# Feed-forward groups of a hybrid decoder layer: two gate/up tiles of the next group ahead of each down projection, and the last tile in halves

### Which function is being tuned?

```python
D_MODEL, D_FF = 1024, 2816        # per core: 2048 prompt tokens and 128 sample tokens

def rms_norm(x, g):
    xf = x.astype(jnp.float32)
    y = xf * lax.rsqrt(jnp.mean(xf * xf, axis=-1, keepdims=True) + EPS)
    return (y * g.astype(jnp.float32)).astype(x.dtype)

# hybrid_layer: projections, GLA, S5, output projection
...
    x = x + rms_norm(mix, g_post_mix)                     # x1 in the kernel

    h = rms_norm(x, g_pre_ffn)
    f = (jax.nn.silu(h @ w_gate) * (h @ w_up)) @ w_down
    x = x + rms_norm(f, g_post_ffn)
    return x, S, h_re, h_im
```

### What does the change do?

The gate/up tiles 0 and 1 of the next group stand in front of the down projection, in the programs of TensorE and ScalarE; on VectorE their multiplications stand in front of the last output tile of the group, since they overwrite `actT`. The x1 loads of tiles `gfirst + 6` to `gfirst + 9` are issued in front of the group's stores. The norms of the next group's x1 are split into a square and a root at other places, and the transposes move from tiles (6, 10, 14, 18) to (7, 9, 14, 18). The norm and the output of tile 15 move behind the gates of the last group. The last tile is squared, scaled and stored in two halves of 512 columns.

```diff
--- before.py
+++ after.py
@@ -264,12 +264,19 @@
     gfirst = [0, 4, 8, 12, 16]
     TFF = NFF // 2
 
+    AHEAD = 2
+    LASTO = 16
+
+    def norms(gi):
+
+        return ((11, 13), (11, 13), (15, 17), (17, 17)) if gi == 0 else ((3, 5), (4, 5), (8, 11), (10, 11))
+
     def nextgroup(gi):
         return list(range(gfirst[gi + 1], min(gfirst[gi + 1] + 4, 17))) if gi + 1 < len(groups) else []
 
     def spots(gi):
 
-        return (14, 16, 18, 20) if gi == 0 else (6, 10, 14, 18)
+        return (14, 16, 18, 20) if gi == 0 else (7, 9, 14, 18)
 
     def Xv(b):
         X = X5.rearrange("p i r c -> p (i r c)")
@@ -543,13 +550,19 @@
         s.wait_ge(*T.at("mixer_act"))
         s.dma_start(out=gpf_row, in_=g_post_ffn.partition_broadcast(128)).then_inc(*T.up("dma_gpf", ("gpf_row",), by=16))
         for gi, (row0, ng, ydst, yrow0) in enumerate(groups):
-            if gi + 1 < len(groups):
-                for n in range(max(6, gfirst[gi + 1]), min(gfirst[gi + 1] + 4, 17)):
-                    xload(n)
+            for n in range(gfirst[gi] + 6, min(gfirst[gi] + 10, 17)):
+                xload(n)
             for j in range(ng // 128):
                 o = gfirst[gi] + j
                 s.dma_start(out=x1o, in_=x1d[row0 + j * 128:row0 + (j + 1) * 128, :]).then_inc(
                     *T.up("dma_x1o", ("x1o", o), by=16))
+                if o == LASTO:
+                    for half in range(2):
+                        c = slice(512 * half, 512 * half + 512)
+                        s.wait_ge(*T.at("Oh", half))
+                        s.dma_start(out=ydst[yrow0 + j * 128:yrow0 + (j + 1) * 128, c], in_=ot[:, c]).then_inc(
+                            *T.up("dma_y", ("y_out", o), by=16))
+                    continue
                 s.wait_ge(*T.at("O", o))
                 s.dma_start(out=ydst[yrow0 + j * 128:yrow0 + (j + 1) * 128, :], in_=ot).then_inc(
                     *T.up("dma_y", ("y_out", o), by=16))
@@ -922,11 +935,14 @@
         for gi, (row0, ng, ydst, yrow0) in enumerate(groups):
             nt = ng // 128
             nxt = nextgroup(gi)
-            p.wait_ge(*T.at("h2T", gfirst[gi] + nt - 1))
-            for ff in range(TFF if gi == 0 else 0, NFF):
+            for ff in range(TFF if gi == 0 else AHEAD, NFF):
                 gate_up(gi, ff)
                 if nxt and ff in spots(gi):
                     ffn_tr(nxt.pop(0))
+            if gi + 1 < len(groups):
+                p.wait_ge(*T.at("h2T", gfirst[gi + 1] + groups[gi + 1][1] // 128 - 1))
+                for ff in range(AHEAD):
+                    gate_up(gi + 1, ff)
             if gi == 0:
                 p.wait_ge(*T.at("wd"))
             p.wait_ge(*T.at("actT", gi, NFF - 1))
@@ -937,6 +953,8 @@
                     for ff in range(NFF):
                         ins = mm(W[:, half * 512:(half + 1) * 512], lhsT=actT[:, ff, j * 128:(j + 1) * 128],
                                  rhs=wds[ff // 11][:, ff % 11, half * 512:(half + 1) * 512], start=ff == 0, stop=ff == NFF - 1)
+                    if o == LASTO and half == 0:
+                        full(ins, "downh", o)
                 full(ins, "down", o)
 
 
@@ -1248,14 +1266,20 @@
                     *T.up("act_back", ("rsf", f), ("mixer_act",)))
 
 
-        def fnorm(n):
-            X1, s_ = x1r[n % 2], fst[n % 2]
+        def fsquare(n):
             a.wait_ge(*T.at("x1r", n))
             if n >= 2:
                 a.wait_ge(*T.at("ftr", n - 2))
-            seq("act_ffn", actv(fhn[n % 2], X1, AF.Square, accum_out=s_[:, 0:1]))
+            seq("act_ffn", actv(fhn[n % 2], x1r[n % 2], AF.Square, accum_out=fst[n % 2][:, 0:1]))
+
+        def froot(n):
+            s_ = fst[n % 2]
             seq("act_ffn", actv(s_[:, 1:2], s_[:, 0:1], AF.Ln, bias=eps_t, scale=1.0 / D))
             actv(s_[:, 2:3], s_[:, 1:2], AF.Exp, scale=-0.5).then_inc(*T.up("act_ffn", ("frs", n)))
+
+        def fnorm(n):
+            fsquare(n)
+            froot(n)
 
         def gate_silu(gi, ff):
             ng = groups[gi][1]
@@ -1296,6 +1320,27 @@
             a.copy(h2Ts[(n // 4) % 2][:, :, (n % 4) * 128:(n % 4 + 1) * 128], bank("w", "ftr", n).rearrange("p (q t) -> p q t", q=8)).then_inc(
                 *T.up("act_ffn", ("free", "ftr", n), ("h2T", n)))
 
+        def onorm(o):
+            s_ = fst2[o % 2]
+            a.wait_ge(*T.at("full", "down", o))
+            if o >= 1:
+                a.wait_ge(*T.at("y_out", o - 1))
+            seq("act_ffn", actv(ot, bank("o" if o % 2 else "w", "down", o), AF.Square, accum_out=s_[:, 0:1]))
+            seq("act_ffn", actv(s_[:, 1:2], s_[:, 0:1], AF.Ln, bias=eps_t, scale=1.0 / D))
+            actv(s_[:, 2:3], s_[:, 1:2], AF.Exp, scale=-0.5).then_inc(*T.up("act_ffn", ("ors", o)))
+
+        def lastnorm():
+            s_ = fst2[LASTO % 2]
+            a.wait_ge(*T.at("full", "downh", LASTO))
+            W = bank("w", "down", LASTO)
+            a.wait_ge(*T.at("actT", len(groups) - 1, NFF - 1))
+            seq("act_ffn", actv(sgt[0], W[:, 0:512], AF.Square, accum_out=s_[:, 0:1]), ("dsq", 0))
+            seq("act_ffn", actv(s_[:, 1:2], s_[:, 0:1], AF.Identity, bias=eps_t, scale=1.0 / D))
+            a.wait_ge(*T.at("full", "down", LASTO))
+            seq("act_ffn", actv(sgt[1], W[:, 512:1024], AF.Square, accum_out=s_[:, 3:4]), ("dsq", 1))
+            seq("act_ffn", actv(s_[:, 0:1], s_[:, 3:4], AF.Ln, bias=s_[:, 1:2], scale=1.0 / D))
+            actv(s_[:, 2:3], s_[:, 0:1], AF.Exp, scale=-0.5).then_inc(*T.up("act_ffn", ("ors", LASTO)))
+
         a.wait_ge(*T.at("x1_out", 16))
         a.wait_ge(*T.at("x1_out", 15))
         a.wait_ge(*T.at("states_out"))
@@ -1304,26 +1349,26 @@
         for gi, (row0, ng, ydst, yrow0) in enumerate(groups):
             nt = ng // 128
             nxt, sp_ = nextgroup(gi), spots(gi)
-            for ff in range(TFF if gi == 0 else 0, NFF):
+            for ff in range(TFF if gi == 0 else AHEAD, NFF):
                 gate_silu(gi, ff)
-                if ff == (12 if gi == 0 else 2):
-                    for n in nxt[:2]:
-                        fnorm(n)
-                if ff in sp_:
-                    k = sp_.index(ff)
-                    if k < len(nxt):
-                        fevac(nxt[k])
-                    if k + 2 < len(nxt):
-                        fnorm(nxt[k + 2])
-            for j in range(nt):
-                o = gfirst[gi] + j
-                s_ = fst2[o % 2]
-                a.wait_ge(*T.at("full", "down", o))
-                if o >= 1:
-                    a.wait_ge(*T.at("y_out", o - 1))
-                seq("act_ffn", actv(ot, bank("o" if o % 2 else "w", "down", o), AF.Square, accum_out=s_[:, 0:1]))
-                seq("act_ffn", actv(s_[:, 1:2], s_[:, 0:1], AF.Ln, bias=eps_t, scale=1.0 / D))
-                actv(s_[:, 2:3], s_[:, 1:2], AF.Exp, scale=-0.5).then_inc(*T.up("act_ffn", ("ors", o)))
+                if ff in sp_ and sp_.index(ff) < len(nxt):
+                    fevac(nxt[sp_.index(ff)])
+                for k, (fq, fl) in enumerate(norms(gi)):
+                    if ff == fq and k < len(nxt):
+                        fsquare(nxt[k])
+                for k, (fq, fl) in enumerate(norms(gi)):
+                    if ff == fl and k < len(nxt):
+                        froot(nxt[k])
+            if gi + 1 < len(groups):
+                for ff in range(AHEAD):
+                    gate_silu(gi + 1, ff)
+            if ng == 128:
+                onorm(LASTO - 1)
+                lastnorm()
+            else:
+                for j in range(nt):
+                    if gfirst[gi] + j < LASTO - 1:
+                        onorm(gfirst[gi] + j)
 
 
     def dve_prog(v):
@@ -1701,6 +1746,28 @@
                 yield 19 + 3.5 * ff
                 gate_mul(0, ff)
 
+        def out_(o):
+            v.wait_ge(*T.at("ors", o))
+            seq("dve_ffn", stt(ot, bank("o" if o % 2 else "w", "down", o), fst2[o % 2][:, 2:3], gpf_row, ALU.mult, ALU.mult),
+                ("free", "down", o))
+            v.wait_ge(*T.at("x1o", o))
+            tt(ot, ot, x1o, ALU.add).then_inc(*T.up("dve_ffn", ("O", o)))
+
+        def lastout():
+            W, s_ = bank("w", "down", LASTO), fst2[LASTO % 2]
+            v.wait_ge(*T.at("y_out", LASTO - 1))
+            for half in range(2):
+                c = slice(512 * half, 512 * half + 512)
+                v.wait_ge(*T.at("dsq", half))
+                tt(ot[:, c], W[:, c], gpf_row[:, c], ALU.mult).then_inc(*T.up("dve_ffn"))
+            v.wait_ge(*T.at("ors", LASTO))
+            T.after(v, "dve_ffn")
+            v.wait_ge(*T.at("x1o", LASTO))
+            for half in range(2):
+                c = slice(512 * half, 512 * half + 512)
+                stt(ot[:, c], ot[:, c], s_[:, 2:3], x1o[:, c], ALU.mult, ALU.add).then_inc(
+                    *T.up("dve_ffn", ("Oh", half), ("O", LASTO)))
+
         pipeline(FRONT, MIDG, MIDS, BACK, None, TAIL, START, START2)
         v.wait_ge(*T.at("mixer_pe"))
         v.wait_ge(*T.at("x1_out", 16))
```

(28 more changed lines are left out.)

### What did one profiled run look like?

How to read it: one execution, slowest core, us unless ns; L and a number is a source line. 1 busy time by engine, 2 the same in 40 slices (tenths; PEclk the granted TensorE clock), 3 DMA queues, 4 the chain that set the end, 5 groups by cost and what they waited for, 6 DMA issues and landing times.

```text
span 1026.3 us, 18673 instructions; the slowest of 8 cores (1009.4 to 1026.3 us)
## 1 busy us (share of the span) xinstructions
PE 870.2 (85%) x6752; PEld 490.0 (48%) x6752; DVE 523.1 (51%) x883; ACT 487.8 (48%) x855; POOL 79.4 (8%) x149
## 2 busy tenths in 40 slices
PE   0457678898787979874989899999999999999986
PEld 0334455565555656542534444444444444444464
DVE  6666878888887868888123213321232212311131
ACT  5783666767667666546345522541245212311131
POOL 3003111111111111100004000000000000000000
PEclk9975889898998989886889999999999999999999
DMA  8726974383736545196806913200231003100220
GB/s 268 242 61 93 169 158 104 78 169 64 160 90 124 115 87 126 35 245 222 292 36 118 207 51 109 97 1 1 82 126 39 1 1 124 62 1 1 82 83 22
DMA packets 43197, 106.41 MB, mean 104 GB/s; under 512 B 5057, under 2 KB 18514, under 8 KB 41954
## 3 DMA queue, kind: packets, MB, share of 16 engines
q1 hardware_dynamic: 28994, 85.28, 26.1%
q0 software_dynamic: 14112, 19.93, 14.9%
HBM read 102.42 MB, written 34.23 MB: 133 GB/s over the span
## 4 chain that ended last, share of the span: by engine, by line
PE 69%; DVE 10%; ACT 9%; issue 7%; DMA 4%; SPq 0%; ACTq 0%; DVEq 0%
PE bankA L885 14%; PE bankV L885 14%; PE pairW L938 8%; PE pairO L938 7%; PE bankA L626 6%; PE bankV L626 3%; PE pairO L872 3%; PE pairW L872 3%; DMA wst<-w_in 2%; PE bankA L639 2%; DMA x1r<-x_scratch 1%; DVE tp L1597 1%; PE pairW L842 1%; PE pairW L852 1%; DVE X L1601 1%
## 5 line engine op out<-in xcount | busy, mean ns | idle before, releaser
L1691 DVE TENSOR_TENSOR actT<-sgt,bankV 128x512 bf16<-128x512 f32 (+1 forms) x110 | 66.5, 607 | 216.6 <-PE bankV L885 173.4
L1266 ACT ACTIVATE sgt<-bankA 128x512 f32<-128x512 f32 (+1 forms) x110 | 57.5, 533 | 165.0 <-PE bankA L885 153.1
L885 PE MATMUL bankA<-h2T,wgA 128*128 128x512 bf16 (+1 forms) x440 | 91.5, 351 | 7.1 <-ACT sgt L1266 7.1
L626 PE MATMUL bankA<-hT,win 128*128 128x256 bf16 (+3 forms) x648 | 83.4, 291 | 12.6 <-ACT vb L1063 6.2
L885 PE MATMUL bankA<-h2T,wgB 128*128 128x512 bf16 (+1 forms) x440 | 89.9, 347 | 2.9 <-ACT sgt L1266 2.9
L885 PE MATMUL bankV<-h2T,wuA 128*128 128x512 bf16 (+1 forms) x440 | 91.1, 350 | 0.8 <-DVE actT L1691 0.8
L885 PE MATMUL bankV<-h2T,wuB 128*128 128x512 bf16 (+1 forms) x440 | 89.9, 347 | 0.0
L626 PEld LDWEIGHTS bankA<-hT,win 128*128 128x128 bf16 (+1 forms) x648 | 65.2, 107 | 25.6 <-issue 15.0
L885 PEld LDWEIGHTS bankA<-h2T,wgA 128*128 128x128 bf16 x440 | 39.7, 98 | 49.3 <-issue 10.0
L885 PEld LDWEIGHTS bankV<-h2T,wuA 128*128 128x128 bf16 x440 | 40.1, 99 | 43.7 <-issue 3.1
L885 PEld LDWEIGHTS bankV<-h2T,wuB 128*128 128x128 bf16 x440 | 39.8, 98 | 41.5
(11 more groups left out here) (299 smaller groups left out, 1478.1 us busy)
## 6 DMA issues: line engine op xcount, KB each, us to landing
x_scratch<-xf SPq DMA_DIRECT2D x17, 512.0 KB, 4.1
x1r<-x_scratch SPq DMA_DIRECT2D x17, 512.0 KB, 5.7
x1o<-x_scratch SPq DMA_DIRECT2D x17, 512.0 KB, 4.2
wst<-w_in SPq DMA_DIRECT2D x8, 1032.0 KB, 9.0
xt<-xp SPq DMA_DIRECT2D x16, 512.0 KB, 7.2
xf<-xp SPq DMA_DIRECT2D x16, 512.0 KB, 11.9
yp<-ot SPq DMA_DIRECT2D x16, 512.0 KB, 2.9
wg_bf<-w_gate POOLq DMA_DIRECT2D x32, 176.0 KB, 9.9
```

The source lines that it names most:

```text
L626: ins = mm(bk[0:M, o0:o0 + ntb], lhsT=win[:, kt, c0:c0 + M], rhs=hT[:, kt, 0:ntb], start=kt == 0, stop=kt == 7)
L885: ins = mm(bk[:, 0:ng], lhsT=wt[half][:, kt, c0:c0 + 128], rhs=h2T[:, kt, 0:ng], start=kt == 0, stop=kt == 7)
L1266: actv(sgt[ff % 2][:, 0:ng], bank("a", "gate", gi, ff)[:, 0:ng], AF.Silu).then_inc(*T.up("act_ffn", ("free", "gate", gi, ff), ("sgt", gi, ...
L1691: tt(actT[:, ff, 0:ng], sgt[ff % 2][:, 0:ng], bank("v", "up", gi, ff)[:, 0:ng], ALU.mult).then_inc(*T.up("dve_ffn", ("free", "up", gi, ff) ...
```

### How fast was the old version?

| what | value |
|---|---|
| time, median of 3 (lowest to highest) | 1030.54 us (1028.82 to 1031.08) |
| the profiled execution's own time | 1027.88 us |
| its span, slowest core (all cores) | 1026.3 us (1009.4 to 1026.3) |
| TensorE busy | 870.2 us, 85% |
| VectorE busy | 523.1 us, 51% |
| ScalarE busy | 487.8 us, 48% |
| mean granted TensorE clock, slowest core (all cores) | 0.935 (0.935 to 0.952) |

### What was predicted before the run?

The prediction took the feed-forward phase to be bound by TensorE, waiting only at a few seams; 4.2 + 3.4 + 3.2 = 10.8 us off 1030.5 gave about 1019.7 us, range 1016.5 to 1023.0.

### What happened to the run time?

The kernel now needs 1.7% less time.

The changed kernel took 1011.55 us (median of 4, 1010.66 to 1012.8) against 1030.13 us before, a ratio of 0.9834 with a 95% interval of 0.9811 to 0.9858. The forecast was 1019.7 us, with a range from 1016.5 to 1023.0: the direction was right, the gain was 1.7 times the forecast, and the time lies outside the range. In some executions the cores of one die show a lower granted clock (0.84 to 0.85 in place of some 0.94 in one of the unchanged kernel, which took 1116.65 us); these are left out of every number here.

What follows compares the result with a forecast made beforehand.

Steps and rivals of the forecast that it cites:

- The seams: Before the down projections: five waits for the last gated tile, 4.9 us in all; four go, giving back 4.2 us.
- The waits for the gate and up banks: Gate and up matmuls wait 2.6 and 0.8 us for ScalarE's and VectorE's bank reading; all 3.4 us expected to go.
- The clock: In the feed-forward phase, from about 596 us to the end: TensorE's granted clock at nine tenths or more throughout.
- one piece to an x1 load queued behind a store: Part of the 3.4 us of bank waits: hangs on an x1 load queued behind a store, now issued earlier.
- For the narrow group: Start of the last, 128-token group: most of the 3.4 us falls there, ScalarE still at the previous tile's norm.
- The tail: After the last matmul: half the square hidden 0.5, table load gone 1.28, VectorE passes halved 1.4; 3.2 us saved.
- "Nothing else moves.": Rest of the kernel: weights, matmul counts and the mixer stay as before, so no further term.
- The other side: In the mixer: a lower granted clock (0.935 against 0.952, 15 us) could make the time 1034 us; slower given 0.02.

### Why the direction was right and the size was wrong

The main cause of the gain is that TensorE waits less in the feed-forward part, and a smaller part that the tail behind its last matmul is shorter. From the first matmul on the second half of `w_gate` to the end (the stretch), the kernel before took 475.8 and 477.5 us in two traces (mean of eight cores) and the changed one 461.6. Of the mean of 15.0 us, 4.8 are the four seams in front of the down projections, 3.3 a wait for a gate bank in the first group with the slow clock after it (less a new wait of 0.7 to 1.8 us for a norm), 0.9 smaller waits in the groups after it, 2.9 the start of the narrow last group, and 3.2 the tail. Taking one part away at a time agrees in kind: without the tiles ahead the kernel took 1022.1 us, with the norm of tile 15 put back in front of the third gate of the narrow group 1017.4, with the first group's norms at their old places 1015.9 and 1018.9, against 1011.6. With 15.0 us in place of 10.8 the time would already have been below the range; the other 3.6 us are taken up at the end.

**The seams, 4.2 us forecast, 4.8 measured.** The forecast was that the down projection no longer waits for the last gated tile in four of five places, and so it was. The size was read from the idle time in the waits view, 1.05 us each. The issue of the last up matmul ends at 711.51 us and the down projection starts at 712.72, which is 1.2; and the segment of a group without any other wait went from 117.0 to 115.8 us.

**The waits for the gate and up banks, 3.4 us forecast, 7.0 measured.** This is the step that failed. The waits had been read from 590 us on, which leaves out the longest one, near 570 us in the first group: 2.0 to 3.4 us on the eight cores of the first trace and 3.2 to 4.4 in the second. The page had a row for it: the gate matmuls on the second half of `w_gate` idle 2.9 us behind ScalarE, of which the window from 590 us on showed nothing. With the first group's norms put back at their old places the wait was 3.3 to 4.4 us on all cores and the segment grew by 4.4 us.

What caused this wait was in no term of the sum. ScalarE squares x1 tile 6 as soon as its load lands, and it stands still for the load before that. It does so in both kernels: 3.1 to 5.4 us in the two traces before and 4.5 to 5.7 in the changed kernel. What differs is what stands between the square and the next Silu. Before, the root follows at once, and it brings a table load of 1.28 us for itself and another for the Silu behind it (ACT_TABLE_LOAD, which stands wherever ScalarE goes over from Silu to root or back): 4.42 us from the start of the square to the Silu on every core. In the changed kernel the Silu follows the square directly, after 1.35 us. ScalarE before (core 0) and changed (core 2), start us, us, engine, line, operation, count, idle before:

```profile
571.15 1.06 ACT L1256 ACTIVATE fhn<-x1r 128x1024 bf16<-128x1024 f32 x1 [3.97 <-DMA x1r<-x_scratch]
...
572.37 1.28 ACT L1257 ACT_TABLE_LOAD   x1
...
574.27 1.28 ACT L1266 ACT_TABLE_LOAD   x1
575.57 1.08 ACT L1266 ACTIVATE sgt<-bankA 128x512 f32<-128x512 f32 x2
```

```profile
571.62 1.06 ACT L1273 ACTIVATE fhn<-x1r 128x1024 bf16<-128x1024 f32 x1 [4.73 <-DMA x1r<-x_scratch]
...
572.97 0.60 ACT L1290 ACTIVATE sgt<-bankA 128x512 f32<-128x512 f32 x1 [0.20 <-ACT fhn L1273]
```

So most of this part of the gain, an estimated 3.1 us (4.42 less 1.35) of the wait, comes from splitting the norm into a square and a root, with two roots behind one table load. The later place of the square, behind gate tile 15 in place of 14, lets one Silu more pass before ScalarE stands still. No run tried the two apart. Over the whole kernel the table loads fall from 66 to 60, two fewer in each of the first three groups.

**The clock, absent from the forecast.** The forecast had the granted clock at nine tenths or more throughout, from about 596 us on, read from the page of one core, whose clock did not fall there, in slices of 26 us, which average a short fall away. After some of the waits the matmuls ran slower for some 3 us or more. With tile 15's norm early, eight narrow matmuls took 1.06 us in place of 0.61 on six of eight cores, and those segments are 1.6 us longer than on the two others. In the first trace of the kernel before, the clock stayed at 1.00 on core 0 after the wait of 2.88 us and was 0.62 from 570 to 574 us on core 7 after one of 3.43. The segment to the first down projection is 45.9 to 46.3 us on the three cores whose clock fell and 43.1 to 44.0 on the five others. Between 46.3 and 44.0 lie 2.3 us, of which the longer wait (3.43 against 2.88) explains 0.55. On two cores it fell at the start of the narrow group too.

**What frees the bank waits in the groups after the first.** The forecast gave one piece to an x1 load queued behind a store and now issued earlier. That is not what did it: with the loads put back behind the stores, and the norms left at their new places, the stretch was 461.55 us against 461.64. The new places and the split of the norms are enough without the earlier loads. For the narrow group the forecast named the cause rightly, tile 15's norm in ScalarE's way; with it put back TensorE waited 1.6 and 0.8 us again.

**The tail, 3.2 us forecast, 3.2 measured.** The forecast had the first half of the last square hidden, the passes of VectorE halved, and the table load of the root out of the tail. The segment from the last down projection to the end went from 18.6 to 15.4 us. With the last tile whole it was 17.5: 2.1 us belong to the halves and 1.1 to the table load, which the moved norm of tile 15 brings in under the matmuls. In four other kernels with the same tail the segment was 15.2 us, so these sizes are good to some 0.2 us. The Trainium skill, page "ScalarE: Activation LUTs", section "What ACT_TABLE_LOAD costs", gives about 1283 ns for the load itself; the trace agrees, with 1.28 us at 1018.69 before and at 996.41 after. The page adds a drain and comes to some 2.66 us for a switch; here the root starts at 1019.98, 0.01 us after the load, so the measurement decides, and what left the tail was 1.1.

**"Nothing else moves."** This was wrong too, but cost nothing, because the tiles ahead make up for it. A shorter first group would reach its down projection before `w_down` is loaded, and the early x1 loads seem to put the last piece of `w_down` back as well: the slowest piece took 36.0 to 37.9 us from issue to landing in the five traces with early loads (mean of eight cores) and 33.9 to 36.0 in the four with late ones. The two tiles ahead are 6.9 us of work that needs no `w_down`, and with them no core waited for it. Without them TensorE waited 3.2 to 4.4 us for it on four cores and the kernel took 1022.1 us; with the x1 loads late as well it took 1018.7, a difference that the intervals of the two do not quite settle. So in the kernel as changed the tiles ahead are worth 10.6 us on the slowest core and 7.2 on average over the cores, of which the seams are 4.8; the rest hides a wait that the shorter first group, and perhaps the early loads, brought on.

**From 15.0 to 18.6.** Of the other 3.6 us, about half is that the mean span over the cores fell by 16.8 us (1020.4 to 1003.6), more than the stretch did, and the rest that the slowest core stood 9.7 us above that mean before (1030.1) and 8.0 above it after (1011.6). The part ahead of the stretch, which the change does not touch, ended on average over the cores at 543.0 and 546.0 us in the two traces of the kernel before and at 542.1 to 544.5 in the seven others. Whether the 3.6 us are this scatter or an effect of the change stays open.

**The other side.** The fear that a lower clock in the mixer would cost 15 us had no part: the mean granted clock of the cores was 0.938 to 0.947 in the profiled run, against 0.935 to 0.952 before.

### What carries over to other kernels?

Before summing the waits of a bottleneck engine, compare the window's total with the page's total for the same line, and find every wait over 2 us on several cores. Then look at the engine it waits for, and at what stands between the late input and the next release: here a root with two table loads, 3.1 us, stood behind the late square and could be moved, while the late load itself stayed. Price such a wait with what follows it: read the duration of the same matmul just after it, since here 1.6 to 2.8 us more were lost at the lower clock. When a stage becomes shorter, ask which load it will now reach too soon; work that needs no such load, put in front, hides both the seam and the load. Whether a load issued earlier helps or only takes its share of the DMA engines is seen by putting it back alone.

### What did the runs show of the hardware?

TensorE's granted clock fell from 1.00 to 0.50, that is from 2.4 to 1.2 GHz, in the kernel without tiles ahead, behind a wait of 3.38 us: 0.50 from 594 to 598 us, 0.73 to 602, 1.00 after. With the norm of tile 15 early it also fell on six of eight cores after two waits of 1.57 and 0.79 us with a few narrow matmuls around them (0.66 from 980 to 984 us on the slowest core), and on two it did not. The Trainium skill, page "TensorE: Matmul & The Clock Gate", section "Part 1: The HAM clock gate (the "warmup" mystery)", has these two levels and says that idleness brings the lower one; the traces agree. Waits of 1.05 us at the seams did not lower it.

Each switch of ScalarE between the Silu and the root cost a table load of 1.28 us; the squares, copies and read-outs beside either of them brought none. The kernel before had 66 such loads and the changed one 60.

The x1 loads issued by SyncE seem to slow the `w_down` loads issued by GpSimd although they are on different queues: with two x1 loads more the slowest piece of `w_down` landed after 36.8 us in place of 34.7, as means over five and four traces, with 2 us between two traces of the same kernel. The Trainium skill, page "DMA: Bandwidth & Descriptors", section "Queues, rings and completion order", says that each DMA engine takes turns between the queues it has work for; the later landing fits that, and no run here shows the turns themselves.
